# All four chunks of a depthwise convolution on VectorE, with bias and maximum ahead of its taps in every attention slot

### What does this kernel compute?

```python
for i in range(DEPTH):                      # DEPTH = 2
    u = h @ w_in[i]                         # (272, 1024) @ (1024, 3840)
    q, k, v = ...                           # 8 query heads, 2 key heads, 64 wide
    y_attn = sliding_window_attention(q, k, v, sinks[i], rel_bias) @ w_attn_proj[i]
    y_conv = conformer_conv(u[..., V_END:GLU_END], conv_dw[i], ...) @ w_conv_proj[i]
    mix = (sigmoid(u[..., GLU_END:GA_END]) * y_attn
           + sigmoid(u[..., GA_END:GC_END]) * y_conv) @ w_out[i]
    h = layer_norm(ALPHA * h + mix, ...)
    ...                                     # feed-forward or experts

def conformer_conv(u, dw, db, g, b):
    val, gate = jnp.split(u, 2, axis=-1)
    h = val * jax.nn.sigmoid(gate)          # 512 channels
    h = depthwise_conv(h, dw, taps=31) + db # causal, one filter of 31 taps per channel
    return jax.nn.silu(layer_norm(h, g, b))
```

### What was edited?

VectorE makes all 31 taps of all four chunks; ScalarE's `products` and GpSimd's `conv_sums` go, with their semaphores. In a slot VectorE now does the WL piece, bias and maximum of slot t, the taps, then the normalisation of slot t itself. ScalarE copies a finished head's output (AO) at the end of slot 4k + 6 rather than early in slot 4k + 7.

```diff
@@ GpSimd
-            def conv_sums(layer, c0, n):
-                for w in range(1, TAPS):
-                    for x in range(POOL_CONV):
-                        pool.wait_ge(s_prd, (layer * TAPS + w) * POOL_CONV + x + 1)
-                        ...
-                        pool.tensor_tensor(y, y, PRD[:, at:at + n], ALU.add).then_inc(s_pcv, 1)
...
                 bias_row_copies(i)
-                c0, n = (0, L1) if i == 0 else (NMETA, SEQ)
-                conv_sums(i, c0, n)
             window_bias()
@@ TensorE
-                pe.wait_ge(s_pcv, (i + 1) * POOL_STEPS)
-                norm(f"cv{i}", CONV, ONESC, c0, n, s_cv, lambda c: DVE_CONV * (i + 1), last_slots)
+                norm(f"cv{i}", CONV, ONESC, c0, n, s_cv, lambda c: KCV * (i + 1), last_slots)
@@ ScalarE
-            def products(layer, c0, n, lo, hi):
-                ...
-                            made = act.activation(PRD[:, at:at + n], HPAD[:, c, c0 + w:c0 + w + n], ACT.Copy, scale=tap)
-                        made.then_inc(s_prd, 1)
...
                 def slot(t):
                     if t == 0:
                         values()
-                    if t >= 7 and t % 4 == 3:
-                        it = (t - 7) // 4
-                        act.wait_ge(s_pv, a.unit0 + 4 * (it + 1))
-                        act.activation(AO[:, it, a.lo:a.hi], PS[7][:, a.lo:a.hi], ACT.Copy).then_inc(s_ao, 1)
                     if 0 <= t - 2 < SLOTS:
                         copy_turned(t - 2)
                     if t < SLOTS:
                         exps(t)
+                    if t >= 6 and t % 4 == 2:
+                        it = (t - 6) // 4
+                        act.wait_ge(s_pv, a.unit0 + 4 * (it + 1))
+                        act.activation(AO[:, it, a.lo:a.hi], PS[7][:, a.lo:a.hi], ACT.Copy).then_inc(s_ao, 1)
...
-                    products(i, c0, n, *taps(4 + s))
-                products(i, c0, n, *taps(6))
-                    slot(SLOTS + 3)
+                    slot(SLOTS + 2)
-                    products(i, c0, n, *((min(lo + 2, hi), hi) if h else (lo, min(lo + 2, hi))))
@@ VectorE
                 for w in range(lo, hi):
-                    for c in range(DVE_CONV):
+                    for c in range(KCV):
                         x = HPAD[:, c, c0 + w:c0 + w + n]
                         ...
                         elif w < TAPS - 1:
-                            dve.wait_ge(s_dve, own.value - DVE_CONV + 1)
+                            dve.wait_ge(s_dve, own.value - KCV + 1)
                             own.inc(dve.scalar_tensor_tensor(y, x, tap, y, ALU.mult, ALU.add))
...
                     if t:
-                        normalised(t - 1)
                         low(*slot_piece(p, t))
+                    biased(t)
                     conv(i, c0, n, *((min(lo + 2, hi), hi) if h else (lo, min(lo + 2, hi))))
-                    biased(t)
-                normalised(SLOTS - 1)
+                    normalised(t)
                 low(*slot_piece(p, SLOTS))
```

More of the change, by code:

```diff
@@ L47 @@
 TAPS = 31
[L48 to L51, removed]
 GATES_FROM = 7
@@ L386, in build @@
             MRAW = sb("MRAW", [P, W_STEP], where=region)
-        PRD = TMP[:, :, :].rearrange("p a b -> p (a b)")
         MTILE = [MRAW[:, :], TMP[:, :, :].rearrange("p a b -> p (a b)")]
@@ L482, in build @@
         s_cv = sem("s_cv")
-        s_prd = sem("s_prd")
         s_ao = sem("s_ao")
         s_sgm = sem("s_sgm")
-        s_pcv = sem("s_pcv")
         s_mix = sem("s_mix")
@@ L1677, in _ @@
                     ahead(p, s, (1,))
-                taps = lambda s: (CONV_TAPS * (s - CONV_FROM), min(CONV_TAPS * (s - CONV_FROM + 1), TAPS))
                 for s in range(2):
                     copy_step(p, 4 + s, (Q1[:, 2 * s, :], Q1[:, 2 * s + 1, :]), L1, SCALE)
-                    products(i, c0, n, *taps(4 + s))
                 ahead(p, 6, (0,))
@@ L1708, in _ @@
                     s, h = divmod(PIECES * GATES_FROM + t, PIECES)
-                    lo, hi = taps(s)
                     if t:
                         high(*slot_piece(p, t))
-                    products(i, c0, n, *((min(lo + 2, hi), hi) if h else (lo, min(lo + 2, hi))))
                     if t and h == 0:
@@ L2103, in conv @@
                         elif w < TAPS - 1:
-                            dve.wait_ge(s_dve, own.value - DVE_CONV + 1)
+                            dve.wait_ge(s_dve, own.value - KCV + 1)
                             own.inc(dve.scalar_tensor_tensor(y, x, tap, y, ALU.mult, ALU.add))
                         else:
-                            dve.wait_ge(s_dve, own.value - DVE_CONV + 1 + c)
+                            dve.wait_ge(s_dve, own.value - KCV + 1 + c)
                             dve.scalar_tensor_tensor(y, x, tap, y, ALU.mult, ALU.add).then_inc(s_cv, 1)
```

### What did one profiled run look like?

How to read it: one execution, slowest core, us unless ns; L and a number is a source line. 1 busy time by engine, 2 the same in 40 slices (tenths; PEclk the granted TensorE clock), 3 DMA queues, 4 the chain that set the end, 5 groups by cost and what they waited for, 6 DMA issues and landing times.

```text
span 3414.8 us, 64652 instructions
## 1 busy us (share of the span) xinstructions
PE 3210.7 (94%) x26434; PEld 3042.6 (89%) x26434; DVE 2006.4 (59%) x3184; ACT 1625.0 (48%) x2799; POOL 542.1 (16%) x661
## 2 busy tenths in 40 slices
PE   7789997789999999999999999999999999988898
PEld 7679997689999999999999996799999999975898
DVE  6865558655555555667357735583467535765554
ACT  5555445544444444445245535453355424544444
POOL 2400005600000000123001502260013200130000
PEclk9899999899999999999999999999999999989999
DMA  6223543457778877555345531243455435530352
GB/s 245 88 100 129 187 154 119 143 198 275 278 277 298 303 290 266 197 192 198 105 159 187 205 124 34 96 161 106 153 192 187 146 122 190 181 122 0 112 185 99
DMA packets 106059, 580.69 MB, mean 170 GB/s; under 512 B 17105, under 2 KB 29521, under 8 KB 52858
## 3 DMA queue, kind: packets, MB, share of 16 engines
q1 hardware_dynamic: 89376, 489.54, 40.8%
q0 software_dynamic: 13568, 84.91, 7.1%
q10 hardware_dynamic: 2842, 2.34, 0.2%
HBM read 575.08 MB, written 11.04 MB: 172 GB/s over the span
## 4 chain that ended last, share of the span: by engine, by line
PE 82%; DVE 9%; ACT 5%; POOL 2%; issue 2%; DMA 1%; ACTq 0%; SPq 0%; POOLq 0%; DVEq 0%
PE PS L994 73%; DVE CONV L2105 3%; DVE WL L1788 2%; PE PS L1249 2%; PE PS L1035 2%; PE PS L1228 2%; POOL TMP L902 1%; ACT WH L1367 1%; PE PS L1238 1%; PE PS L1137 1%; ACT PT L1614 0%; PE PS L1143 0%; DVE NMX L2019 0%; DMA RAW<-in_w_in 0%; DVE RSTD L1807 0%
## 5 line engine op out<-in xcount | busy, mean ns | idle before, releaser
L1788 DVE TENSOR_TENSOR WL<-RAW,WH 128x1024 fp32r<-128x1024 f32 (+1 forms) x1018 | 1161.5, 1143 | 895.7 <-ACT WH L1367 888.9
L994 PE MATMUL PS<-UH,WH 128*128 128x256 f32 (+1 forms) x5536 | 1544.6, 285 | 54.8 <-DVE UL L1824 23.7
L994 PE MATMUL PS<-UL,WH 128*128 128x256 f32 (+1 forms) x5536 | 1530.3, 283 | 0.0
L994 PE MATMUL PS<-UH,WL 128*128 128x256 f32 (+1 forms) x5536 | 1529.7, 282 | 0.0
L1367 ACT ACTIVATE WH<-RAW 128x1024 fp32r<-128x1024 f32 (+1 forms) x1018 | 985.4, 969 | 933.4 <-PE PS L994 924.8
L994 PEld LDWEIGHTS PS<-UH,WH 128*128 128x128 f32 x5536 | 1047.7, 192 | 78.9 <-issue 67.0
L994 PEld LDWEIGHTS PS<-UL,WH 128*128 128x128 f32 x5536 | 1044.8, 191 | 0.5
L994 PEld LDWEIGHTS PS<-UH,WL 128*128 128x128 f32 x5536 | 1044.7, 191 | 0.0
L994 PE MATMUL PS<-HIDH,WH 128*128 128x256 f32 (+1 forms) x2112 | 549.2, 280 | 0.0
L994 PE MATMUL PS<-HIDH,WL 128*128 128x256 f32 (+1 forms) x2112 | 545.9, 279 | 0.0
L994 PE MATMUL PS<-HIDL,WH 128*128 128x256 f32 (+1 forms) x2112 | 545.7, 279 | 0.0
(11 more groups left out here) (211 smaller groups left out, 2471.1 us busy)
## 6 DMA issues: line engine op xcount, KB each, us to landing
RAW<-in_w_gu SPq DMA_DIRECT2D x255, 1024.0 KB, 5.0
RAW<-in_w_dn SPq DMA_DIRECT2D x168, 704.0 KB, 4.1
MRAW<-in_w_mod POOLq DMA_DIRECT2D x36, 1024.0 KB, 5.7
TMP<-in_w_mod POOLq DMA_DIRECT2D x36, 1024.0 KB, 7.2
RAW<-in_w_in SPq DMA_DIRECT2D x30, 1024.0 KB, 5.7
RAW<-in_w_na SPq DMA_DIRECT2D x20, 1024.0 KB, 5.0
RAW<-in_w_o SPq DMA_DIRECT2D x12, 1024.0 KB, 4.9
RAW<-in_w_proj SPq DMA_DIRECT2D x8, 1024.0 KB, 4.9
```

What stands on the lines that cost most here:

```text
L994: last = pe.matmul(ps[:, a:b], w, m[:, a:b], start=first and a == 0, stop=final and b == n)
L1788: dve.tensor_tensor(WL[slot][:, 0:hi - lo], RAW[:, p.raw(s), lo:hi], WH[slot][:, 0:hi - lo].bitcast(F32), ALU.subtract).then_inc(s_lo, 1)
```

### How long did it take before?

| | |
|---|---|
| time, median of 3 runs | 3410.2 us (3407.2 to 3412.0) |
| profiled execution, its own time | 3416.47 us |
| its span in the profile | 3414.8 us |
| mean granted TensorE clock | 0.971 of full speed |
| busy: PE / PEld | 3210.7 us (94%) / 3042.6 us (89%) |
| busy: DVE / ACT / POOL | 2006.4 us (59%) / 1625.0 us (48%) / 542.1 us (16%) |

### Did it help?

The kernel now needs 1.2% less time.

| | before | after |
|---|---|---|
| time, median of 6 runs each | 3410.7 us (3407.2 to 3415.9) | 3369.4 us (3354.7 to 3391.7) |
| ratio after / before, 95% interval | | 0.9875 (0.9838 to 0.9911) |
| profiled execution, its own time | 3416.47 us | 3357.24 us |
| its span in the profile | 3414.8 us | 3355.6 us |
| reciprocal of the first convolution norm starts at | 199.59 us | 174.57 us |

The kernel is 41.3 us faster by the medians. The two marks are the clean measure of the change, as both layers' slots end just ahead of them: 25.0 us are won in the first layer and 22.7 us in the second, 47.7 us in all.

A forecast was written before the change was run, and what follows sets the result against it. The prediction took VectorE to set the pace: 16 us of waiting plus 2 us of WL pieces make 18 us a layer, counted as 14 after TensorE's share, 28 us in all, giving 3382 us, range 3366 to 3398 us.

The forecast's parts named there:

- VectorE sets the pace of the slots: Where the change acts, VectorE was said to set the pace, busy 90.2 and 90.9 of each 110 us.
- The wait for the exponentials is the cost that goes: In the slots, VectorE's wait between maximum and normalisation, 15.8 us in 16 slots, should go as taps fill it.
- Twice the taps cost VectorE nothing, as each takes half as long: On VectorE, 120 taps at 0.48 us would fill 58 us a layer, as 60 at 0.96 us did.
- The pieces of WL: VectorE's WL pieces, lengthened by GpSimd's sums too, may return 2 us a layer.
- GpSimd is what lengthens a tap: VectorE's taps were read as about 0.95 us under a GpSimd sum and 0.45 to 0.5 without one.
- the named way to the slower side: Taps keep 0.96 us whatever GpSimd does: 60 more cost 58 us a layer, kernel 3490 us; chance of slower 0.07.
- The earlier AO copy removes stalls of TensorE: Copying AO earlier on ScalarE was to remove stalls of TensorE; no separate size was given.
- TensorE gives 4 us a layer back, so 14 us are left: TensorE's 81 us, close below the 92 us left of 110, would cut the 18 us gain to 14 a layer.
- The work after it should only move forward: The work behind the changed stage is TensorE's and was expected only to start earlier; no size given.

### Why the prediction came out right, and which sizes in it were off

**VectorE sets the pace of the slots: right.** It was busy for 90 of 110 us before and is busy for 81.8 of 85 us of the first layer's slots after. With 58 of 124 taps a layer left out, the changed kernel reached the second convolution norm 31 us earlier.

**The wait for the exponentials is the cost that goes: right, and the main cause of the result.** Before, VectorE made a slot's maximum and then stood still until ScalarE had the exponentials, 15.8 us in 16 slots of the first layer and 12.4 in the second, where the prediction had 16 in both. With the taps between the two, it waits 0.8 us in each. The order of the slot (with the AO copy) changed alone, with chunks 2 and 3 left to ScalarE and GpSimd, brought 34.2 of the 47.7 us and a kernel of 3378.5 us (ratio 0.9886, against 3420.4 us for the kernel before on that chip). All taps moved to VectorE alone, in the old order, brought 7.3 us and 3419.0 us (ratio 1.0004, within its interval of nothing), with the wait at 15.8 us still. The order gave more than its wait because it also moved GpSimd's sums off most taps: VectorE's 48 taps there took 30.2 us instead of 43.8, and about 8 us of that came back as longer small operations.

**Twice the taps cost VectorE nothing, as each takes half as long: right, and it even gained a little.** The prediction read 0.48 us from two places where GpSimd had stopped; the changed kernel's median is 480 ns. Its 58 us a layer, before and after, was too much, as taps in a row overlap a little: now they come every 0.42 us (eight in 3.37 us). The 60 taps of before filled 54.7 us of VectorE's time in the first layer and 51.8 in the second, the 120 of now 50.9 and 48.9, which is 3.8 and 2.9 us less.

**The pieces of WL, VectorE's remaining parts of the weights, return 2 us a layer: right.** The 30 pieces of a layer fill 36.3 and 36.4 us instead of 38.2 in each. Hardly any of that lies in the slots, where 16 pieces went from 1225 to 1212 ns.

**GpSimd is what lengthens a tap: right.** With GpSimd silent a tap took 487 ns in the changed kernel, and 487 ns also where 58 taps a layer were left out and the chain had two chunks as before; two chunks beside the sums took 967 ns. ScalarE's products, which stopped together with the sums, are not the reason: with the order alone changed, eight taps beside a product and no sum took 476 to 491 ns. The Trainium skill has the rule, on the page "SBUF — State Buffer", section "SBUF: two separate sides": a VectorE operation with two SBUF inputs and a GpSimd operation that reads SBUF take a port pair in turns, whole instructions at a time, and the second one waits. The traces agree, with 967 against 487 ns and with operations that read PSUM left at their length. This also settles the named way to the slower side, taps that keep 0.96 us: none of 232 took over 500 ns.

**The earlier AO copy removes stalls of TensorE: of no weight.** With the copy alone put back, the kernel took 3373.2 us and reached the second convolution norm 1.3 us later. TensorE's 14.7 us of waiting for it before lay beside VectorE's pace, and went with the order.

**TensorE gives 4 us a layer back, so 14 us are left: this is the step that was wrong.** The stage gave 25.0 and 22.7 us, and nothing was given back. The prediction took TensorE's 81 us as fixed work that would lie close below VectorE's. But it was not fixed: 505 matmuls took 81.1 us in the first layer's slots before, at a granted clock of 0.84 and with long waits between them, and 501 took 74.7 us after, at 0.92. TensorE did not hold VectorE up in the way feared: VectorE waited 0.8 us for exponentials and 0.2 us for a rounded piece in those slots. TensorE's three waits on ScalarE's and VectorE's part of the attention shrank from 28.8 us (14.7 + 7.2 + 6.9) to 7.4 (2.9 + 2.5 + 2.0). It becomes the limit only lower down: with 58 taps a layer left out it was busy all the time, at a clock of 1.00, and a slot took 4.49 us, against 5.15.

Leaving the 4 us out makes 18 us a layer, and the rest is VectorE's too. Between the norm ahead of each of the two stages and its convolution norm, VectorE's idle time fell by 16.4 and 15.8 us and its busy time by 8.1 and 7.0 us. In the first layer the idle time is mostly the wait for the exponentials (15.0); in the second it is that wait (11.6) and 3.4 us less of waiting for rounded pieces, which the prediction did not count. The busy time is mostly that of the taps and of the WL pieces. So 24.5 and 22.8 us are told by VectorE alone; a further 0.5 us of the first layer's 25.0 had been won at the kernel's very first norm.

**"The work after it should only move forward": not refuted, but its own length varies, and that makes the near hit partly luck.** 47.7 us were won at the second convolution norm and 41.3 us by the medians; the interval of the ratio reaches from 30 to 55 us, so the two do not differ beyond the noise. Had the medians shown all 47.7 us, the kernel would have come to 3363 us, outside the range of 3366 to 3398 us. From that mark to the end the six profiled kernels, old order or new, took between 2752 and 2769 us. Each has long stretches of matmuls there in which TensorE is busy at clock 1.00, and such a stretch runs at one of two paces. Three kinds of figures matter in the rows below: PE's busy time, behind it the number of matmuls, and near the end the granted clock. The kernel before in one such stretch:

```profile
2310.00:2340.00 30.00, 30.00 (x257) 30.00 (x256) 15.27 (x19) 11.84 (x17) 0.00 (x0) 1.00 0.43 143
2340.00:2370.00 30.00, 30.00 (x257) 30.00 (x256) 8.59 (x11) 8.32 (x12) 0.00 (x0) 1.00 0.21 71
```

The changed kernel in the same stage:

```profile
2310.00:2340.00 30.00, 30.00 (x267) 30.00 (x266) 10.37 (x16) 7.47 (x10) 0.00 (x0) 1.00 0.25 87
2340.00:2370.00 30.00, 30.00 (x267) 30.00 (x266) 10.39 (x17) 6.89 (x8) 0.00 (x0) 1.00 0.41 141
```

The counts include the two or so matmuls that reach over an edge of the 30 us; start to start, the matmuls lie 117.8 ns apart in the first and 113.3 ns in the second. The whole stage, from one norm's reciprocal to the next, took 282.3 us before (2258.45 to 2540.73) and 273.6 us after (2212.58 to 2486.16). A later stage of the same kind did the same, and these two are worth 17.4 us. Other stretches behind the mark took 5.9 us more, which leaves the 11.5 us that the changed kernel's profile gained there, and with the 47.7 us makes the 59.2 us between the two profiled executions. Nothing in the change touches these stages. An earlier stage of the same kind took 271.8 us in the kernel before, the changed one and the one with the late copy, and 281.9 us with the order alone, with the taps alone and with half the taps. A few such stages at 9 to 10 us each would make up the spread of 37 us between runs of the changed kernel, whose mean clock, 0.972 to 0.974, hardly varies. The spread of the runs without a profile was not traced, so that they differ by this is likely and not shown, and what picks the pace of a stretch stays open.

### What carries over to other kernels?

Where one engine makes A, another answers it, and the first then needs the answer, put independent work of the first between the two: here the same taps, moved by a few lines, were worth 34 us, while moving work between engines was worth 7. Before giving part of VectorE's work to GpSimd, compare the length of VectorE's instructions beside GpSimd's and alone: half of the taps on GpSimd doubled the length of the others, so nothing had been gained by the split (54.7 us of VectorE's time for 60 taps of the first layer, 50.9 for all 120). Judge a change of one stage by a mark at its end in the trace; the runs of one kernel here lie up to 40 us apart.

### What did the runs show of the hardware?

- GpSimd's sums of 128 x 272 lengthen even VectorE's smallest operations with two SBUF inputs. With the order alone changed, NM, one element a partition, took 502 to 646 ns in the eight slots of the first layer where it fell beside a sum and 159 to 161 ns in the other eight. Operations that read PSUM did not change (0.38 us for two, in both kernels).
- The scaling of the exponentials, whose one tensor input lies in SBUF beside one factor a partition, was lengthened too: the two of a slot (128 x 144 and 16 x 16) took 1.27 us beside two sums and 0.43 us in the changed kernel.
- Uninterrupted matmuls of 128 x 256 with a weight load each start every 113.3 or every 117.8 ns, at a granted clock of 1.00 in both. The pace holds for long: stages of 271.8 us kept the faster one throughout, one of 282.3 us the slower one for some 260 us. In other kernels it changed to the faster one some 30 us into a stage. In the changed kernel's profile the reciprocals of the norms bound stages of 271.8, 273.6 and 273.6 us; with the order alone they took 282.0, 273.6 and 273.5 us.
